# Normalised rows kept as two fp16 parts between the routing stage and the expert tiles

### What is the reference?

```python
def trunk(x, ...):
    ...
        mix = jnp.concatenate([o_a, o_d.astype(x.dtype).reshape(B, S, H_D * DH_D)], axis=-1)
        x = x + g1 * jnp.matmul(mix, w_o[l])
        h = rmsnorm(x, norm2_g[l]) * (1 + sc2) + sh2
        x = x + g2 * moe(h, router_w, router_b, moe_w_gate[l], moe_w_up[l], moe_w_down[l])
    y = rmsnorm(x, final_norm_g)

def moe(h, router_w, router_b, wg, wu, wd):
    x = h.reshape(-1, D)
    scores = jax.nn.sigmoid(jnp.matmul(x, router_w).astype(jnp.float32))
    sel = scores + router_b.astype(jnp.float32)
    ...
    masked = jnp.where(jnp.repeat(gmask, per_group, axis=1), sel, -jnp.inf)
    _, top_idx = lax.top_k(masked, TOP_K)
    ...
    hid = jax.nn.silu(jnp.einsum('nd,edf->nef', x, wg)) * jnp.einsum('nd,edf->nef', x, wu)
    y = jnp.einsum('nef,efd->nd', hid * gate[:, :, None], wd)
```

### What was edited?

Each normalised row is written as 1024 fp16 high parts followed by 1024 fp16 low parts: ScalarE rounds the fp32 row to fp16, VectorE subtracts that from the row and stores the rest as fp16. The DRAM rows keep their size. The router's transpose becomes sixteen fp16 products with a unit matrix, two for each block of 128 columns, which add the parts up in fp32. In the expert tiles the gathered parts are transposed separately in fp16, sixteen transposes in place of eight in fp32, and ScalarE and VectorE each copy one part from PSUM; neither waits for the other. Some semaphores of other stages are merged to make room for new ones; this part is left out here.

```diff
-    h2_rows = nc.dram_tensor("h2_rows", [TOK, D], F32, kind="Internal").ap()
+    h2_rows = nc.dram_tensor("h2_rows", [TOK, 2 * D], F16, kind="Internal").ap()
...
-        h2 = [V(a1 + s * D, D) for s in range(2)]; a1 += 2 * D
+        h2p = [V(a1 + s * D, D).bitcast(F16).rearrange("p (g n) -> p g n", g=2) for s in range(2)]; a1 += 2 * D
         bcA2, bcS2 = (V(a1 + i * D, D) for i in range(2)); a1 += 2 * D
         mixh, mixl = [], []
         for _ in range(2):
             for parts in (mixh, mixl):
                 parts.append(V(a1, D // 2).bitcast(F16).rearrange("p (k n) -> p k n", k=KC)); a1 += D // 2
-        opart = h2[1]
-
-        assert a1 <= A_T + 12 * D
+        h2f = V(a1, D); a1 += D
+        opart = h2f
+        id16 = V(o_csT, P // 2).bitcast(F16)
...
-        xg = V(A_MOD, D)
+        xg = V(A_MOD, D).bitcast(F16)
         xgTh = V(A_MOD + D, D // 2).bitcast(F16).rearrange("p (k n) -> p k n", k=KC)
         xgTl = V(A_MOD + D + D // 2, D // 2).bitcast(F16).rearrange("p (k n) -> p k n", k=KC)
         yM = V(A_MOD + 2 * D, D)
+        rowsT = banks[:, 0:D].bitcast(F16)
...
             def store_h2(s):
                 t = ORDER[s]
                 sp.wait_ge(norm_ok, NT + s + 1)
-                sp.dma_start(h2_rows[t * P:t * P + rows_of(t)], h2[s % 2][0:rows_of(t)]).then_inc(h2_out[s % 2], 16)
+                sp.dma_start(h2_rows[t * P:t * P + rows_of(t)], h2p[s % 2][0:rows_of(t)].rearrange("p g n -> p (g n)")).then_inc(h2_out[s % 2], 16)
...
+                if s >= 2:
+                    act.wait_ge(h2_out[s % 2], 16 * (s // 2))
+                    act.wait_ge(h2T_ps, s - 1)
+                act.wait_ge(h2_ok, s + 1)
+                A(h2p[s % 2][0:n, 0], h2f[0:n], ACT.Copy).then_inc(h2_hi, 1)
...
             def high_rows(t):
                 act.wait_ge(xgT_ps, t + 2)
-                A(xgTh.rearrange("p k n -> p (k n)"), banks[:, 0:D], ACT.Copy).then_inc(xgT_hi, 1)
+                A(xgTh.rearrange("p k n -> p (k n)"), rowsT[:, 0:D], ACT.Copy).then_inc(xgT_hi, 1)
...
+            v.tensor_copy(id16, ident).then_inc(sel8_ok, 1)
...
-                if s >= 2:
-                    dve.wait_ge(h2_out[s % 2], 16 * (s // 2))
-                    dve.wait_ge(h2T_ps, s - 1)
-                h = h2[s % 2][0:n]
+                h = h2f[0:n]
                 lk.done(v.scalar_tensor_tensor(out=h, in0=X1[0:n, t], scalar=rs[0:n, t:t + 1], in1=ga, op0=ALU.mult, op1=ALU.mult))
-                v.tensor_tensor(h, h, sh, ALU.add).then_inc(norm_ok, 1)
-                dve.wait_ge(norm_ok, NT + s + 1)
+                v.tensor_tensor(h, h, sh, ALU.add).then_inc(h2_ok, 1)
+                dve.wait_ge(h2_ok, s + 1)
                 if s + 2 < NT:
                     low_mix(s + 2)
+                dve.wait_ge(h2_hi, s + 1)
+                v.tensor_tensor(h2p[s % 2][0:n, 1], h, h2p[s % 2][0:n, 0], ALU.subtract).then_inc(norm_ok, 1)
+                dve.wait_ge(norm_ok, NT + s + 1)
...
             def low_rows(t):
-                dve.wait_ge(xgT_hi, t + 1)
-                v.tensor_tensor(xgTl.rearrange("p k n -> p (k n)"), banks[:, 0:D], xgTh.rearrange("p k n -> p (k n)"),
-                                ALU.subtract).then_inc(xgT_ok, 1)
+                dve.wait_ge(xgT_ps, t + 2)
+                v.tensor_copy(xgTl.rearrange("p k n -> p (k n)"), rowsT[:, D:2 * D]).then_inc(xgT_ok, 1)
...
+                if s == 0:
+                    pe.wait_ge(sel8_ok, 2)
                 for k in range(KC):
-                    last = tr(banks[:, 2048 + n * k:2048 + n * k + n], h2[s % 2][0:n, k * P:(k + 1) * P], ident[0:n, 0:n])
+                    for g in range(2):
+                        last = mm(banks[:, 2048 + n * k:2048 + n * k + n], h2p[s % 2][0:n, g, k * P:(k + 1) * P], id16[0:n, 0:n],
+                                  start=(g == 0), stop=(g == 1), skip_group_check=True)
...
             def rows_T(ks):
                 for k in ks:
-                    last = tr(banks[:, k * P:(k + 1) * P], xg[:, k * P:(k + 1) * P], ident)
+                    for g in range(2):
+                        at = g * D + k * P
+                        last = tr(rowsT[:, at:at + P], xg[:, at:at + P], id16)
...
             def tile(t, s, e, down_count):
+                pe.wait_ge(xgT_hi, t + 1)
                 pe.wait_ge(xgT_ok, t + 1)
```

More of the change, by code:

```diff
@@ L386, in build @@
                 parts.append(V(a1, D // 2).bitcast(F16).rearrange("p (k n) -> p k n", k=KC)); a1 += D // 2
-        opart = h2[1]
-        assert a1 <= A_T + 12 * D
+        h2f = V(a1, D); a1 += D
+        opart = h2f
+        id16 = V(o_csT, P // 2).bitcast(F16)
+        assert a1 <= A_T + 14 * D
         free = [[A_MOD, A_MOD + 2 * D], [A_CONST + _cols["oh"][0], A_CONST + _cols["oh"][0] + GN]]
@@ L452, in build @@
         state_ok = sem("state_ok"); og_cp = sem("og_cp"); gout = sem("gout")
-        sc3_ps = sem("sc3_ps"); sc3_ok = sem("sc3_ok"); kv_ps = sem("kv_ps"); snew_ok = sem("snew_ok")
-        so_ps = sem("so_ps"); osq_ok = sem("osq_ok"); ossq_ok = sem("ossq_ok");
+        gs_ps = sem("gs_ps"); sc3_ok = sem("sc3_ok"); snew_ok = sem("snew_ok")
+        osq_ok = sem("osq_ok"); ossq_ok = sem("ossq_ok");
         rsilu_ok = sem("rsilu_ok"); og_ok = sem("og_ok"); ogT_ps = sem("ogT_ps");
@@ L463, in build @@
         self_ok = sem("self_ok"); slog_ok = sem("slog_ok"); sprod = sem("sprod")
-        slT_ps = sem("slT_ps");         sp_ok = sem("sp_ok"); sexp_ok = sem("sexp_ok"); spT_ps = sem("spT_ps"); sov_ps = sem("sov_ps")
+        sam_ps = sem("sam_ps"); sp_ok = sem("sp_ok"); sexp_ok = sem("sexp_ok")
         smask_ok = sem("smask_ok")
@@ L468, in build @@
         h2_out = [sem(f"h2_out{s}") for s in range(2)]; h2T_ps = sem("h2T_ps"); h2T_ok = sem("h2T_ok"); lr_ps = sem("lr_ps")
-        part_ps = sem("part_ps"); part_ok = sem("part_ok"); sel8_ok = sem("sel8_ok"); slots_ok = sem("slots_ok"); rexp2 = sem("rexp2"); both_ok = sem("both_ok"); rank_ps = sem("rank_ps"); route_ok = sem("route_ok")
+        part_ps = sem("part_ps"); part_ok = sem("part_ok"); sel8_ok = sem("sel8_ok"); h2_ok = sem("h2_ok"); h2_hi = sem("h2_hi"); slots_ok = sem("slots_ok"); rexp2 = sem("rexp2"); both_ok = sem("both_ok"); rank_ps = sem("rank_ps"); route_ok = sem("route_ok")
         zero_ok = sem("zero_ok"); st_zero = sem("st_zero"); st_out = sem("st_out")
@@ L921, in _ @@
             root_rows(1, 4, PT, P)
-            act.wait_ge(so_ps, 1)
+            act.wait_ge(gs_ps, 3)
             A(oG[0:NB, PT], bank(7, 256, NB), ACT.Copy).then_inc(og_cp, 1)
@@ L1019, in _ @@
             A(srow, srow, ACT.Exp, bias=V(o_stat + 1, 1, NB * HD), accum_out=V(o_stat + 2, 1, NB * HD)).then_inc(sexp_ok, 1)
-            act.wait_ge(spT_ps, 1)
+            act.wait_ge(sam_ps, 2)
             act.wait_ge(zero_ok, 1)
@@ L1253, in _ @@
             nc.vector.sem_inc(state_ok, 1)
-            dve.wait_ge(sc3_ps, 1)
+            dve.wait_ge(gs_ps, 1)
             v.tensor_copy(sc3, bank(6, 3 * NB)).then_inc(sc3_ok, 1)
@@ L1292, in _ @@
                     sum_rows(0, 0, 4, P)
-            dve.wait_ge(kv_ps, 1)
+            dve.wait_ge(gs_ps, 2)
             dve.wait_ge(snew_ok, 1)
@@ L1397, in _ @@
                 key_sums(b)
-            dve.wait_ge(slT_ps, 1)
+            dve.wait_ge(sam_ps, 1)
             n = NB * HD
@@ L1416, in mask @@
             def mask(r):
-                dve.wait_ge(sov_ps, r + 1)
+                dve.wait_ge(sam_ps, r + 3)
                 v.tensor_tensor(smask[r].rearrange("p (h d) -> p h d", h=HD), banks[:, 1024 * r:1024 * r + QW].rearrange("p (h d) -> p h d", h=HD),
@@ L1424, in _ @@
                 low_wO(g)
-            dve.wait_ge(sov_ps, 3)
+            dve.wait_ge(sam_ps, 5)
             v.tensor_copy(mixT[:, 2:KC, S:TOK], bank(4, PAIRS * NB).rearrange("p (c b) -> p c b", c=PAIRS))
@@ L1776, in _ @@
                 last = tr(bank(6, 3 * NB)[:, j * NB:(j + 1) * NB], src, ident[0:NB, 0:NB])
-            last.then_inc(sc3_ps, 1)
+            last.then_inc(gs_ps, 1)
             def inner(t):
@@ L1814, in _ @@
                 last = mm(banks[:, 256 * b:256 * b + 256], kz[:, b], proj[0:NB, PT, 256:512], start=True, stop=True)
-            last.then_inc(kv_ps, 1)
+            last.then_inc(gs_ps, 1)
             project_first(7)
@@ L1822, in _ @@
                               start=(b == 0), stop=(b == NB - 1))
-            last.then_inc(so_ps, 1)
+            last.then_inc(gs_ps, 1)
             pe.wait_ge(qkv_ok, 8)
@@ L1963, in _ @@
                 tr(bank(4, CK, n)[:, j * P:(j + 1) * P], lg[:, j], ident)
-            mm(bank(5, 1, n), selfd, C("ones", NB)[:, 0:1], start=True, stop=True).then_inc(slT_ps, 1)
+            mm(bank(5, 1, n), selfd, C("ones", NB)[:, 0:1], start=True, stop=True).then_inc(sam_ps, 1)
             pe.wait_ge(sp_ok, 2)
@@ L1967, in _ @@
                 tr(bank(6, 2 * n)[:, j * n:(j + 1) * n], srow[:, j * P:(j + 1) * P], ident[0:n, 0:n])
-            tr(bank(7, n, NB), pself, ident[0:n, 0:n]).then_inc(spT_ps, 1)
```

(3 more changed lines are left out.)

### What does the profiler show before the change?

How to read it: one execution, slowest core, us unless ns; L and a number is a source line. 1 busy time by engine, 2 the same in 40 slices (tenths; PEclk the granted TensorE clock), 3 DMA queues, 4 the chain that set the end, 5 groups by cost and what they waited for, 6 DMA issues and landing times.

```text
span 1301.1 us, 19293 instructions
## 1 busy us (share of the span) xinstructions
PE 1079.5 (83%) x7225; PEld 601.0 (46%) x7226; DVE 571.4 (44%) x958; ACT 493.2 (38%) x828; POOL 125.7 (10%) x118
## 2 busy tenths in 40 slices
PE   4599999989999999996379995099999999999900
PEld 1255567655565656564035443044554554555400
DVE  1544342532323232326457556445435435444358
ACT  1432252242334343333043223056356456444333
POOL 0000001000000000006110012310010100100031
PEclk9699996889999999999579997599999999999955
DMA  9955410091303131019922115659988898879165
GB/s 333 328 176 197 136 26 1 13 348 42 100 14 96 29 84 38 23 48 273 264 91 83 66 65 175 242 185 378 360 281 293 286 353 304 286 269 358 62 226 181
DMA packets 128410, 231.43 MB, mean 178 GB/s; under 512 B 10491, under 2 KB 49176, under 8 KB 128183
## 3 DMA queue, kind: packets, MB, share of 16 engines
q1 hardware_dynamic: 114280, 195.01, 45.0%
q0 software_dynamic: 7168, 21.06, 4.7%
q10 hardware_dynamic: 6896, 14.45, 2.9%
HBM read 196.62 MB, written 33.87 MB: 177 GB/s over the span
## 4 chain that ended last, share of the span: by engine, by line
PE 73%; DMA 7%; DVE 6%; SPq 6%; ACT 4%; issue 3%; POOL 1%; POOLq 0%; DVEq 0%; ACTq 0%
PE banks L2125 8%; PE banks L2011 7%; PE banks L1701 7%; PE banks L1702 7%; PE banks L1703 7%; PE banks L2089 4%; PE banks L2091 4%; PE banks L2090 4%; PE banks L2135 3%; PE banks L1934 2%; PE banks L2148 2%; PE banks L1853 2%; DMA arena<-in_w_o_dram 2%; DMA arena<-slot_rows,ids 1%; PE banks L1905 1%
## 5 line engine op out<-in xcount | busy, mean ns | idle before, releaser
L1563 DVE SCALAR_TENSOR_TENSOR arena<-arena 128x2048 f16<-128x2048 f32 x64 | 143.8, 2288 | 104.6 <-ACT arena L1069 104.6
L1701 PE MATMUL banks<-arena 128*128 128x384 f16 (+4 forms) x536 | 177.5, 331 | 1.4 <-DVE arena L1202 1.4
L1702 PE MATMUL banks<-arena 128*128 128x384 f16 (+4 forms) x536 | 177.2, 331 | 0.0
L1703 PE MATMUL banks<-arena 128*128 128x384 f16 (+4 forms) x536 | 177.2, 331 | 0.0
L1069 ACT ACTIVATE arena<-arena 128x2048 f16<-128x2048 f32 x64 | 118.9, 1910 | 48.6 <-issue 24.1
L2125 PE MATMUL banks<-arena 128*128 128x512 f32 x256 | 113.7, 597 | 0.0
L2089 PE MATMUL banks<-arena 128*128 128x512 f16 x256 | 98.1, 383 | 4.5 <-DVE arena L1591 2.6
L2090 PE MATMUL banks<-arena 128*128 128x512 f16 x256 | 97.8, 382 | 0.0
L2091 PE MATMUL banks<-arena 128*128 128x512 f16 x256 | 97.8, 382 | 0.0
L2011 PE MATMUL banks<-arena 128*128 128x512 f16 x384 | 89.2, 395 | 0.0
L976 ACT ACTIVATE arena<-arena 128x128 f32<-128x128 f32 (+7 forms) x96 | 53.4, 557 | 73.0 <-DVE arena L1336 73.0
(11 more groups left out here) (335 smaller groups left out, 1601.7 us busy)
## 6 DMA issues: line engine op xcount, KB each, us to landing
arena<-in_moe_w_gate_dram SPq DMA_DIRECT2D x32, 1024.0 KB, 6.2
arena<-in_moe_w_up_dram SPq DMA_DIRECT2D x32, 1024.0 KB, 8.8
arena<-in_moe_w_down_dram SPq DMA_DIRECT2D x16, 2048.0 KB, 12.6
arena<-in_w_ada_dram SPq DMA_DIRECT2D x12, 2048.0 KB, 12.4
arena<-in_w_in_dram SPq DMA_DIRECT2D x18, 512.0 KB, 6.2
slot_rows<-arena SPq DMA_DIRECT2D x2, 4096.0 KB, 20.1
slot_rows<-arena ACTq DMA_DIRECT2D x32, 256.0 KB, 7.3
out_dram<-arena SPq DMA_DIRECT2D x15, 512.0 KB, 3.3
```

The costliest lines, as they stand in the source:

```text
L1563: v.scalar_tensor_tensor(out=w_lo[s][p // 2][:, part], in0=stage[p], scalar=WS, in1=w_hi[s][p // 2][:, part], op0=ALU.mult, op1=ALU.subtra ...
L1701: mm(out, hTh[:, k, tok], wh(k), start=(first and k == ks[0]), stop=False)
L1702: mm(out, hTh[:, k, tok], wl(k), start=False, stop=False)
L1703: done = mm(out, hTl[:, k, tok], wh(k), start=False, stop=(last and k == ks[-1]))
```

### How long did it take before?

| what | value |
|---|---|
| median of 3 runs | 1304.36 us (1297.55 to 1311.65) |
| span of the profiled execution | 1301.1 us |
| TensorE busy | 1079.5 us (83%) |
| VectorE busy | 571.4 us (44%) |
| ScalarE busy | 493.2 us (38%) |
| chain that ended last, TensorE's share | 73% |

### What did the forecast say?

The prediction took TensorE to set the pace in the expert tiles, with the new cost in the routing stage. Its terms, 3 - 1.2 + 4.6 + 1, gave about 7 us more: 1311 us, range 1299 to 1324.

### Faster or slower?

The kernel needs nearly the same time, 0.44% more.

The change made the kernel slower by about 0.4 per cent: 1308.99 us against 1304.21 us (medians of 20 runs each), ratio 1.0044 with a 95% interval of 1.0027 to 1.0062, which is 3.5 to 8.1 us. All ratios here leave out slow executions, those more than 1.5% above the fastest of their kernel. The profiled execution's span is 1304.3 us.

What follows compares the result with a forecast made beforehand.

Steps and rivals of the forecast that it cites:

- The expert tiles are bound by TensorE: In the expert tiles TensorE sets the pace: 5.36 us of products, then 1.02 us of transposes per half tile.
- never short of a gather after the first tile: In the expert tiles, the transposes' 33.9 us wait is the one gap before the first tile; gathers cost the same.
- Sixteen fp16 transposes cost what eight fp32 ones did: In the expert tiles, sixteen fp16 transposes should take about 0.9 us against 1.02 us for eight fp32: no gain.
- 3 us put down in case loading weights for only 128 columns is slower: In the expert tiles, a possible loss of perhaps 0.3 us in each of 24 tiles, put at 3 us.
- the main case: In the expert tiles, only the rate of fp16 products limits the sixteen transposes: about 0.9 us, so no gain.
- The parts are made side by side: Before the first expert tile, the two parts no longer come one after the other, giving back 1.2 us once.
- The serial tail: At the routing stage's end, the tile before the last choice and the last tile each add 2.3 us, 4.6 together.
- TensorE waits 1 us more at a count of the chosen experts ahead of the tail: In the routing stage, 1 us added for an earlier count.
- The strongest way to the other side: Expert-tile transposes at half cost: TensorE wins 0.5 us in 33 tiles, about 1292 us with the tail; no separate chance.

### Why was the prediction right, and where two of its terms were off?

The forecast was about 7 us more (1311 us) and the result is 4.8 us more by the medians, 5.7 us by the ratio. The main cause is that the routing stage waits for the high and low parts, in two places. At its end, ScalarE's copy (1.06 us) and VectorE's subtraction (1.23 us) of two tiles lie on the serial path, and the stretch from the seventh projection to the last tile's transposes grew from 23.0 to 28.0 us. At its start, TensorE waits 2.07 us for the parts of the tile of eight samples and runs its next projection at a lower granted clock (mean 0.89 and not 1.00), and the stretch from the first projection to the end of the seventh grew from 98.2 or 99.9 us (two profiles) to 103.2 us. Four of its seven projections took 11.8 to 12.2 us and not 10.5 us, where two or three did before; the wait and these longer projections add up to the 3.4 to 5.0 us. When the router read the fp32 row for all tiles and the subtractions were moved into VectorE's idle time, with everything else as changed, the stretches were 23.1 and 99.9 us, and the whole kernel took 1303.8 us against 1300.76 us for the kernel before in the runs beside it, a ratio of 1.0005 (0.9972 to 1.0038). Such intervals are wide: the stretches tell the causes apart, one profile for each kernel, and the totals only agree with them.

- The expert tiles are bound by TensorE and never short of a gather after the first tile: right. The only wait of these transposes is the one ahead of the first tile, 34.0 us after and 33.9 us before.
- Sixteen fp16 transposes cost what eight fp32 ones did, with 3 us put down in case loading weights for only 128 columns is slower: the main case was right, the 3 us were not needed. A half tile's sixteen took 1.00 us against 1.02 us, and 22 tiles took 28.2 us against 28.1 us. With the expert tiles put back to fp32 and the routing stage left as changed, the kernel was still slower than before (1309.43 us, ratio 1.0034, 1.0005 to 1.0063). The Trainium skill's page "TensorE: Matmul & The Clock Gate", section "Part 4: PE-mode transpose", gives about 390 ns for one 128x128 transpose of bf16 in isolation and about 275 ns in one kernel. In the trace of the kernel after one of fp16 lasted 0.219 us, but back to back one came every 1.00/16 = 0.063 us, and it is this distance that a tile pays.
- The parts are made side by side, which is worth 1.2 us once, before the first tile: right. The first gate product waits 1.25 us where it waited 2.58 us, 1.3 us less. The low part also got shorter, 0.69 us as a copy against 1.24 us as a subtraction, which buys nothing as ScalarE's 1.02 us copy ends last. The Trainium skill's page "VectorE: DVE Perf Modes", section "The perf-mode tier table", has copies at up to twice the rate of the two-operand form where an operand lies in PSUM; 0.69 against 1.24 us agrees.
- The serial tail takes the copy and the subtraction twice, 4.6 us: right, 28.0 - 23.0 = 5.0 us, as VectorE stands still for 1.27 us for each copy and then subtracts for 1.23 us. With the router reading the fp32 row for the last two tiles alone this stretch went back to 23.3 us, and the time to 1305.33 us (ratio 1.0008, 0.9975 to 1.0041).
- TensorE waits 1 us more at a count of the chosen experts ahead of the tail: this is the term that was mis-sized, and in the change the wait is another one. The early stretch grew by 3.4 to 5.0 us, by the two profiles of before, while of the counts only the third waits longer than before, by 0.33 us. Three things were left out: the tile of eight samples pays for the full row length; VectorE's subtractions also hold up the first choice of experts, so there are two waits in a row, of which the second shows once the first is taken away (2.07 us for the sample tile in the change; none there but 2.30 us at the first count, when all tiles were routed from fp32 rows); and the projection after such a wait ran at a lower granted clock: the one right after the wait for the sample tile's row took 11.8 to 12.2 us in all three kernels that have this wait, and 10.53 us in all five profiles that don't.
- The strongest way to the other side, transposes at half the cost, was priced at 0.5 us in 33 tiles and 1292 us. The trace of before has 192/8 = 24 groups of these transposes, which would give 12 us and about 1297 us. It did not happen: 1.00 us against 1.02 us.

That the sum came out near the result was in part luck: the 3 us that the transposes didn't cost stood in for the 2.4 to 4 us by which the early wait was underpriced.

### What carries over to other kernels?

Here a step put between a producer and a consumer cost nothing that showed under long products, and its full length where the pipeline was filling or draining. So price such a step at the first and the last tile, whatever their number of rows. If only the store needs a new format, feed the next product from the old one and make the new one in the producer's idle time: here that took back the whole cost in the stretches, though the totals are too wide to show it. Where the start of a stage moves by 12.7 us between profiles, compare the stretch between two events inside it and not the span.

### What did the runs show of the hardware that wasn't expected?

TensorE's projections in the routing stage come in two lengths, about 10.5 and 12.2 us for the same 48 products. In the view by window of the kernel after, a long one has a mean granted clock of 0.86 and a short one of 1.00, that is partly 1.2 GHz and wholly 2.4 GHz; 10.5/0.86 = 12.2, so the clock is the whole difference:

```profile
698.80:710.60 11.80, 11.80 (x48) 5.04 (x47) 7.50 (x14) 3.45 (x5) 1.21 (x1) 0.86 0.26 90
...
714.80:724.90 10.10, 10.10 (x49) 4.60 (x47) 5.07 (x5) 2.13 (x3) 0.00 (x0) 1.00 0.32 106
```

From the third projection on they mostly alternate, and which ones are long differs between two profiles of the same kernel before: the fourth and sixth of seven in one, the third, fourth and sixth in the other. With the change the second, third, fifth and seventh were long. A wait of 1.2 to 2.1 us ahead of the second projection always came with a long second one (three of three kernels, against none of five profiles without the wait); what else decides the phase stays open.
